# Stick-breaking attention of the prompt: two score buffers in place of three, another order on TensorE, no preload of an activation table

**Profile.** How to read it: one execution, slowest core, us unless ns; L and a number is a source line. 1 busy time by engine, 2 the same in 40 slices (tenths; PEclk the granted TensorE clock), 3 DMA queues, 4 the chain that set the end, 5 groups by cost and what they waited for, 6 DMA issues and landing times. The chain is left out here.

```text
span 2987.5 us, 57263 instructions
## 1 busy us (share of the span) xinstructions
PE 2584.6 (87%) x23978; PEld 2254.7 (75%) x23978; DVE 1221.3 (41%) x1856; ACT 841.3 (28%) x1308; POOL 186.3 (6%) x276
## 2 busy tenths in 40 slices
PE   4978989977997779999958889889779977899998
PEld 3868978554996558999957789786549965599998
DVE  4464432341775532222345544333426654332223
ACT  1432022531333522211123320235313334221111
POOL 0012010200110000000000220101001100000000
PEclk9989779996998979999979886899879989899999
DMA  4201622075233092455232025330742321925552
GB/s 135 70 17 35 198 80 78 30 225 164 75 86 99 9 286 90 168 208 181 92 108 71 3 73 161 94 94 15 237 144 78 89 87 39 266 89 179 191 207 73
DMA packets 256946, 345.48 MB, mean 116 GB/s; under 512 B 31800, under 2 KB 215322, under 8 KB 255100
## 3 DMA queue, kind: packets, MB, share of 16 engines
q1 hardware_dynamic: 256684, 341.76, 36.8%
HBM read 322.65 MB, written 102.68 MB: 142 GB/s over the span
## 5 line engine op out<-in xcount | busy, mean ns | idle before, releaser
L410 PE MATMUL ps<-x_hi,w_hi 128*128 128x272 f32 x2656 | 792.4, 298 | 43.1 <-DVE w_lo L390 40.0
L410 PE MATMUL ps<-x_hi,w_lo 128*128 128x272 f32 x2656 | 779.2, 293 | 0.0
L410 PE MATMUL ps<-x_lo,w_hi 128*128 128x272 f32 x2656 | 777.9, 293 | 0.0
L410 PEld LDWEIGHTS ps<-x_hi,w_hi 128*128 128x128 f32 x2656 | 513.7, 193 | 55.0 <-issue 35.9
L410 PEld LDWEIGHTS ps<-x_lo,w_hi 128*128 128x128 f32 x2656 | 513.9, 193 | 1.7
L410 PEld LDWEIGHTS ps<-x_hi,w_lo 128*128 128x128 f32 x2656 | 512.7, 193 | 0.0
L390 DVE TENSOR_TENSOR w_lo<-ring,w_hi 128x2048 fp32r<-128x2048 f32 (+3 forms) x148 | 224.9, 1533 | 395.2 <-ACT w_hi L380 376.8
L380 ACT CAST w_hi<-ring 128x2048 fp32r<-128x2048 f32 (+3 forms) x148 | 188.0, 1290 | 410.0 <-DMA ring<-in_w_in_dram 291.0
L427 PE MATMUL ps<-w_hi,x_hi 128*128 128x256 f32 (+1 forms) x480 | 136.7, 285 | 10.1 <-DVE x_lo L2517 10.1
L427 PE MATMUL ps<-w_hi,x_lo 128*128 128x256 f32 (+1 forms) x480 | 137.1, 286 | 0.0
L427 PE MATMUL ps<-w_lo,x_hi 128*128 128x256 f32 (+1 forms) x480 | 136.2, 284 | 0.0
(11 more groups left out here) (349 smaller groups left out, 4123.8 us busy)
## 6 DMA issues: line engine op xcount, KB each, us to landing
ring<-in_w_in_dram SPq DMA_DIRECT2D x58, 1024.0 KB, 5.5
c_rows<-in_cache_c_kv_dram SPq DMA_DIRECT2D x40, 768.0 KB, 15.2
ring<-in_w_in_dram SPq DMA_DIRECT2D x58, 512.0 KB, 4.2
out_c_kv_sample_dram<-in_cache_c_kv_dram SPq DMA_DIRECT2D x16, 1524.0 KB, 19.5
pages_early<-in_cache_b_k_dram SPq DMA_DIRECT2D x64, 256.0 KB, 3.3
pages_early<-in_cache_b_v_dram SPq DMA_DIRECT2D x64, 256.0 KB, 3.3
c_rows<-in_cache_c_kv_dram SPq DMA_DIRECT2D x32, 384.0 KB, 11.6
b_qkv<-in_cache_b_v_dram SPq DMA_DIRECT2D x40, 256.0 KB, 3.3
```

The lines of the kernel that those rows point to most:

```text
L410: last = pe.matmul(o[:, half, 0:HALF], self.w[w][:, i % 2, k, c * P:(c + 1) * P], self.x[x][:, k, half * HALF:(half + 1) * HALF], start=(k ...
```

**Starting point.**

| quantity | before |
|---|---|
| median of 3 runs | 2995.41 us (2989.15 to 2996.32) |
| profiled execution, its own time | 2989.15 us |
| span of its profile | 2987.5 us |
| TensorE busy, share of the span | 2584.6 us, 87% |
| VectorE busy | 1221.3 us, 41% |
| ScalarE busy | 841.3 us, 28% |
| GpSimd busy | 186.3 us, 6% |
| mean granted TensorE clock | 0.906 |

**Reference program.**

```python
z = jnp.einsum('bqhd,bkhd->bhqk', q, k_all) * (HEAD_DIM ** -0.5) + bias
before = k_idx[None, :] < q_idx[:, None]
log_beta = jax.nn.log_sigmoid(z)
log_rest = jnp.where(before, log_beta - z, 0.0)
later = lax.cumsum(log_rest, axis=3, reverse=True) - log_rest
w = jnp.where(before, jnp.exp(log_beta + later), 0.0)
return jnp.einsum('bhqk,bkhd->bqhd', w, v_all)
```

**Change tried.** Two pairs of buffers, by the parity of the head, replace the three score buffers and the one for the biased scores. ScalarE's first pass over head h therefore waits for y of head h-2, where it waited for y of head h-3; VectorE's wait for its own previous result goes. On TensorE, y of head i-2 is issued between the scores of head i and the sums of head i-1, where it was issued behind the sums. ScalarE's explicit preload of the table set `natural_log_exp_and_others` is taken out, which leaves the loads of tables in this stage to automatic placement. The diff, whole:

```diff
--- before.py
+++ after.py
@@ -1508,8 +1508,7 @@
     wid = [512 - P * s for s in range(4)]
     c2 = ExitStack()
     kt = e.sb("bk_tok", [P, 5, B_WIDTH], c=c2)
-    rests = [e.sb(f"sb_rest{s}", [P, NQ], c=c2) for s in range(3)]
-    biased = e.sb("sb_biased", [P, NQ], c=c2)
+    bufs = [[e.sb(f"sb{s}_{n}", [P, NQ], c=c2) for n in range(2)] for s in range(2)]
     kz = e.sb("k_alone", [P, 2, SEQ], c=c2)
     (kz_done, z_mm, abs_done, ln_done, re_done, sp_done, spm_done, cum_mm, w_done, wm_done, y_mm, y_done) = [e.sem("sb_" + s) for s in
         ("k_alone", "z_mm", "abs", "ln", "scores", "sp", "sp_masked", "cum_mm", "w", "w_masked", "y_mm", "y")]
@@ -1546,9 +1545,19 @@
                         last = pe.matmul(z[:, col[s]:col[s] + wid[s]], kz[:, h % 2, s * P:(s + 1) * P], qT[:, h // 2, s * P:SEQ],
                                          start=(s != 3), stop=False, skip_group_check=True)
                     last.then_inc(z_mm, 1)
+                if i >= 2:
+                    h = i - 2
+                    R, w = slice(64 * (h % 2), 64 * (h % 2) + 64), bufs[h % 2][0]
+                    pe.wait_ge(wm_done, h + 1)
+                    if h >= 4 and h % 2 == 0:
+                        pe.wait_ge(y_done, h // 2 - 1)
+                    for s in range(4):
+                        last = pe.matmul(ps[R, 6 + h // 2 % 2, s * P:SEQ], vt[:, s, h * HD:(h + 1) * HD], w[:, col[s]:col[s] + wid[s]],
+                                         start=(s == 0), stop=(s == 3), skip_group_check=True)
+                    last.then_inc(y_mm, 1)
                 if 1 <= i <= B_HEADS:
                     h = i - 1
-                    z, sp_ = bank(h), rests[h % 3]
+                    z, sp_ = bank(h), bufs[h % 2][0]
                     pe.wait_ge(spm_done, h + 1)
                     for s in range(4):
                         for j in range(s, 4):
@@ -1556,31 +1565,20 @@
                             last = pe.matmul(z[:, o:col[s] + wid[s]], K["tri" if j == s else "allneg"][:, :],
                                              sp_[:, col[j]:col[j] + wid[j]], start=False, stop=(j == 3), skip_group_check=True)
                     last.then_inc(cum_mm, 1)
-                if i >= 2:
-                    h = i - 2
-                    R, w = slice(64 * (h % 2), 64 * (h % 2) + 64), rests[h % 3]
-                    pe.wait_ge(wm_done, h + 1)
-                    if h >= 4 and h % 2 == 0:
-                        pe.wait_ge(y_done, h // 2 - 1)
-                    for s in range(4):
-                        last = pe.matmul(ps[R, 6 + h // 2 % 2, s * P:SEQ], vt[:, s, h * HD:(h + 1) * HD], w[:, col[s]:col[s] + wid[s]],
-                                         start=(s == 0), stop=(s == 3), skip_group_check=True)
-                    last.then_inc(y_mm, 1)
 
         @block.scalar
         def _(a):
             A = e.cA
-            a.preload_act_table_set("natural_log_exp_and_others")
             for i, (t0, m) in enumerate(TOK_TILES):
                 a.wait_ge(k_mm, i + 1)
                 a.copy(kt[0:m, i, :], ps[0:m, 4 + i % 2, :]).then_inc(k_done, 1)
             for i in range(B_HEADS + 2):
                 if i < B_HEADS:
                     h = i
-                    b0 = rests[h % 3]
+                    b0 = bufs[h % 2][0]
                     a.wait_ge(z_mm, h + 1)
-                    if h >= 3:
-                        a.wait_ge(y_mm, h - 2)
+                    if h >= 2:
+                        a.wait_ge(y_mm, h - 1)
                     a.activation(b0[:, :], bank(h), ACT.Abs, bias=e.bias_b[:, h:h + 1]).then_inc(abs_done, 1)
                     a.wait_ge(abs_done, h + 1)
                     A(a, a.activation(b0[:, :], b0[:, :], ACT.Exp, scale=-1.0))
@@ -1588,7 +1586,7 @@
                 if 1 <= i <= B_HEADS:
                     h = i - 1
                     a.wait_ge(cum_mm, h + 1)
-                    a.activation(rests[h % 3][:, :], bank(h), ACT.Exp, bias=e.bias_b[:, h:h + 1]).then_inc(w_done, 1)
+                    a.activation(bufs[h % 2][0][:, :], bank(h), ACT.Exp, bias=e.bias_b[:, h:h + 1]).then_inc(w_done, 1)
                 if i >= 2 and i % 2 == 1:
                     a.wait_ge(y_mm, i - 1)
                     a.copy(yb[:, (i - 2) // 2, 0:SEQ], ps[:, 6 + (i - 2) // 2 % 2, :]).then_inc(y_done, 1)
@@ -1614,9 +1612,7 @@
                 R = slice(64 * (h % 2), 64 * (h % 2) + 64)
                 v.tensor_copy(qbd[R, h // 2, :, 4 * h:4 * h + 4], qT[R, h // 2, SEQ:NT].rearrange("p (b t) -> p b t", t=4))
             for h in range(B_HEADS):
-                b0, b1 = rests[h % 3], biased
-                if h:
-                    v.wait_ge(sp_done, h)
+                b0, b1 = bufs[h % 2]
                 v.wait_ge(abs_done, h + 1)
                 v.tensor_scalar(b1[:, :], bank(h), e.bias_b[:, h:h + 1], None, ALU.add).then_inc(re_done, 1)
                 v.wait_ge(re_done, h + 1)
@@ -1629,7 +1625,7 @@
         def _(g):
             for i in range(B_HEADS + 1):
                 if i < B_HEADS:
-                    b0 = rests[i % 3]
+                    b0 = bufs[i % 2][0]
                     g.wait_ge(sp_done, i + 1)
                     for s in range(4):
                         d = b0[:, col[s]:col[s] + P]
```

**Predicted.** The prediction took one chain through TensorE and ScalarE, 12.6 us a head, as the bound: 3.6 more a head, 29 for eight heads, with the samples' loads 32 to 34 a layer, 66 in both; 3062 us, range 3036 to 3086.

**Outcome.** Run time went up by 2.5%.

| quantity | before | after |
|---|---|---|
| median | 2995.86 us (2989.15 to 3001.08, 4 runs) | 3071.15 us (3069.15 to 3072.83, 4 runs) |
| ratio to before, 95% interval | | 1.0252 (1.0233 to 1.0270) |
| span of the profile | 2987.5 us | 3062.6 us |
| table loads of ScalarE | 22 | 62 |
| prompt part, layer one: first scores to last copy of y | 80.41 us | 121.91 us |

The kernel became slower by 2.5%, 75.3 us. The last two lines are differences of start times: 598.00 - 517.59 and 2082.73 - 2002.26 before, 637.70 - 515.79 and 2160.18 - 2038.52 after. Together the two prompt parts grew by 82.7 us, so the whole loss, and a little more, lies there.

What follows compares the result with a forecast made beforehand.

Steps and rivals of the forecast that it cites:

- Two loads in each head: Prompt heads on ScalarE: without the preload, automatic placement alternates an Exp set with an Ln set, two 1.28 us loads.
- A cycle of 12.6 us: Prompt head: scores, y, Abs, Exp, load, Ln, load, weights in one chain, 12.32 us plus 0.3 of hand-offs; before, 8.99.
- gaps of over 3 us: TensorE in the prompt heads: idle gaps this long each head may lower its clock and stretch scores and y; no size.
- the sum of 66 us: Both layers' added time: 29 us for eight heads plus the samples' part, 32 to 34 us a layer.
- The loads of the samples' part, 2.6 us or more a layer: Samples' part: one half's two table loads, 2.6 us, lie on the path; the other half's are partly hidden.
- the way to a time that is not slower: Whole kernel: one table set, and other stages or samples' page loads absorb the slip, about 2992 us; within 0.3% chance 0.03.
- one table set for both functions: Prompt heads: one set serves Exp and Ln, weights follow sums directly; 1.5 us more a head, 24 in both layers: 3019.

**Why the prediction was right, and where it was short.**

The prediction was 3062 us with a range of 3036 to 3086; measured were 3071.15 against 2995.86. The direction and the mechanism held; one term was left without a price and another was put on the path where it is not. That the total came within some 9 us is in part luck, as these errors go opposite ways.

**The main cause.** Two waits that are cheap apart came to stand in one chain. Taking out the preload brought 40 more table loads of 1.28 us, two in every head, between Exp and Ln and between Ln and the weights. Giving up the third score buffer made Abs wait for a y that TensorE issues behind the scores. TensorE's scores and y and ScalarE's Abs, Exp, load, Ln, load and weights then follow one another, and the next scores wait for the weights, so that a head took 14.4 us in place of 9.0. No part does this by itself. With the loads alone, in the old order and with three buffers, the kernel was 23.3 us slower than before. With the new order and two buffers but the preload kept it was 36.8 us slower. With the new order and the loads but three buffers it was 39.8 us slower, hardly more than with the preload kept. All together cost 75.3 us: under the new order the loads are worth 3 us with three buffers (39.8 - 36.8, two kernels that also differ in the buffers) and 38.5 with two (75.3 - 36.8).

**Two loads in each head: right.** Automatic placement put a load ahead of every Ln and of every Exp that comes next after an Ln: 62 loads in all, where there were 22. From the end of Exp (557.71 us) to the start of Ln (559.03) it is 1.32 us, the load and 0.04 on its two sides. The Trainium skill's page "ScalarE: Activation LUTs", section "What ACT_TABLE_LOAD costs", has 1283 ns for a load, and the trace agrees. The same section of the Trainium skill adds a drain of about 1380 ns to every switch; that is not in these rows, so the measured 1.32 us decides. The Trainium skill's page "ScalarE: Activation LUTs", section "Table sets: the hidden batching unit", has one set with both Exp and Ln and counts one load for the pair; the kernel before, which preloads that set, shows this, and the kernel that leaves the choice to automatic placement does not.

**A cycle of 12.6 us: right at full clock, short as measured.** The sum had every step of the chain, and with TensorE's wait filled by useless products a head took 12.85 us. The changed kernel took 14.4. The step that failed was the clock: the prediction said that gaps of over 3 us may lower it and that this stretches scores and y, but gave it no number and left it out of the sum of 66 us. It measured 1.5 us a head. Behind each wait (3.56 to 3.84 us) the scores ran at a mean granted clock of 0.50 to 0.62 and took 3.8 to 4.5 us to the start of y, not 2.3, and in some heads y was slow too (2.8 to 3.1). With the wait filled the clock was 1.00 and the prompt part 10.3 us shorter in one layer and 10.5 in the other. That it is the wait, and not the operands or the banks, the filled kernel shows: the scores, their operands and their banks are the same, and only TensorE's idle time differs.

**The loads of the samples' part, 2.6 us or more a layer: wrong.** They do move the end of the first half's work by 3.5 us (from the last copy of y in the prompt part, 89.49 us before, 92.96 after), and then the time comes back. These are the copies that end the two halves in layer one, in the timeline of the kernel before and then of the changed one:

```profile
687.49 0.21 ACT L1780 COPY yb<-ps 128x64 f32<-128x64 f32 x1 [12.90 <-PE ps L1748]
...
723.06 0.21 ACT L1780 COPY yb<-ps 128x64 f32<-128x64 f32 x1 [33.19 <-PE ps L1748]
```

```profile
730.66 0.21 ACT L1776 COPY yb<-ps 128x64 f32<-128x64 f32 x1 [12.90 <-PE ps L1744]
763.64 0.21 ACT L1776 COPY yb<-ps 128x64 f32<-128x64 f32 x1 [30.61 <-PE ps L1744]
```

The second half went from 35.57 to 32.98 us. TensorE waits there for value pages, and its waits for DMA in that half fell from 14.1 to 12.6 us in layer one and from 15.2 to 12.7 in layer two; its products took 19.1 us in place of 20.2 in layer one, at a mean granted clock of 0.60 in place of 0.55. The two add up to the 2.6 us. That the pages, met later, had had more time to land is a reading and not shown. To the first table load of the next stage the whole samples' part takes 144.72 us before and 145.18 after, and in layer two 145.36 and 145.03. In the three other kernels with these loads the same stretch changed by -3.4 to +2.3 us, without one direction. The step that failed was to call a delay on one engine a delay of the end without asking what that stretch waits for last.

**The whole.** The prompt parts lost 41.5 and 41.2 us, where the sum had 29 for each; in layer one 3.2 of it lie ahead of the third head's scores, 26.9 in the five heads from there and 11.4 behind the last scores. The samples' parts lost nothing, where the sum had 3 to 5 us for each. That is 82.7 against 75.3 measured. The other 7 us lie in stretches that the change doesn't touch, such as 1.8 us ahead of the first layer's prompt part, and 4.1 between the second layer's group-norm table load and its first scores. This second one is the clock: before, the stretch took 60.61 us at a mean granted clock of 0.92, in the changed kernel 56.54 us at 1.00. With the preload kept it was 60.6, with the loads alone 56.5, with the new order, the loads and three buffers 60.4, so it goes by no one part of the change. The forecast of 66 us thus had 25 us too little for the prompt parts, some 8 too much for the samples' parts and nothing for these 7.

Of the way to a time that is not slower, one table set for both functions did not come true; the samples' part did take up its own 3.5 us, and nothing took up the prompt parts' 82.7.

Left open: the new order alone, with three buffers and the preload, was not run, nor two buffers under the old order. That it, and not the two buffers, costs most of the 36.8 us with the preload kept is read from the trace and not shown by a run: there ScalarE is at the weights 0.54 us before the sums are done, so the wait for y ends nothing, and the head takes 10.73 us, as it does with three buffers, the new order and the loads.

**What to carry to other kernels.**

A buffer that seems idle may be what keeps two chains apart: before giving it up, add up the chain that its absence closes, with every load and hand-off in it, and compare that with the busiest engine's cycle. Check in the trace how many table loads run before trusting automatic placement with two functions that alternate; the cost is two loads a round, and a slack of a few microseconds hides them or not. When a chain opens a wait on TensorE like the 3.57 us a head here, price the slower clock behind it as well (1.5 us a head here), and not the wait alone.

**What the runs showed of the hardware beyond the expectation.**

TensorE's wait of 1.51 us left the clock at 1.00 over 58 us of such heads, and its wait of 3.56 us and more, once a head, brought each following set of scores to a mean of 0.50 to 0.62; filling the wait with products that nobody reads gave back 20.8 us over the two prompt parts. Waits between these two came out either way, so the length alone does not settle it: ahead of the last y, a wait of 2.51 us in the kernel with the preload put back was followed by 0.59, and one of 2.52 us in the changed kernel by 1.00. The Trainium skill's page "TensorE: Matmul & The Clock Gate", section "What's actually happening", describes a gate that sets the array's clock by how busy it has been of late; the rows at 0.58 and 1.00 agree with it.
